# A two-layer diffusion trunk: score products spread over the gate stage, a parted gate store, late v gathers, early modulation sums

## The edit

Nine whole score rows are now placed in the gate stage instead of eight. The first stands in front of it, in the place of the warming matmuls, and the other eight are taken apart into 64 products, one behind each of the 64 gate groups. Of the last gate block, only the part for the first 16 of the 128 expert tiles (the first two chunks) is stored at once. The first seven blocks' share of these chunks is loaded while the last block is still being made; the small store and the last block's share follow, and the rest of the last block is stored behind them. In layer 1, the v gather and the sum of a group stand six groups behind its u gather and dot product, with ten weight windows instead of four. In the merge, the column sums and the first spread sum are ahead of unit 0.

```diff
@@ -1550,10 +1550,11 @@
                         for g in beside[n]:
                             turn_group(pe, b, tp, lambda t, n: b.y[:, t, n // 4, (n % 4) * P:(n % 4) * P + P], g, NQ,
                                        turned, lo_done, g)
-                    if n == 1 and l == 0:
+                    if n == 0 and l == 0:
                         for i in range(2):
                             last = sum_columns(pe, b, pc[:, i * KD:i * KD + KD], b.late_sums[:, 1 + i, :])
                         last.then_inc(columns, 1)
+                        sum_everywhere(pe, b, pg[:, :], b.late_sums[:, 0, 0:512]).then_inc(piece, 1)
                     if n == 2:
                         pe.wait_ge(lo_done, turn_groups(NB * 4, NQ))
                     if c >= 1 and j == 0:
@@ -1580,11 +1581,9 @@
                                 last = product(pe, acc[:, NQ + t, :], yhi[:, k, r], ylo[:, k, r],
                                                b.whi[:, n % b.spl, cs], b.wlo[:, n % b.low_spl, cs], k4 == 0, k4 == 3)
                     last.then_inc(multiplied, 1)
-                    if n < len(pieces):
-                        c = pieces[n]
-                        if n:
-                            pe.wait_ge(piece_kept, n)
-                        sum_everywhere(pe, b, pg[:, :], b.late_sums[:, 0, c * 512:c * 512 + 512]).then_inc(piece, 1)
+                    if n == 1 and pieces:
+                        pe.wait_ge(piece_kept, 1)
+                        sum_everywhere(pe, b, pg[:, :], b.late_sums[:, 0, 512:1024]).then_inc(piece, 1)
 
 
 def out_project(nc, b, a, l, landed, key_load, key_landed):
@@ -1829,7 +1828,7 @@
 AHEAD = ACTS - 2
 BESIDE_QUERIES = PH
 BESIDE_CHOICE = 11
-BESIDE_GATES = 8
+BESIDE_GATES = 9
 AFTER_KEYS = BESIDE_QUERIES + BESIDE_CHOICE
 AFTER_GATES = AFTER_KEYS + BESIDE_GATES
 assert AFTER_GATES <= AHEAD
@@ -1887,14 +1886,20 @@
 
     def score_whole(self, pe, out, e):
 
-        pe.wait_ge(self.row_in[e % U_RING], 16 * (e // U_RING + 1))
-        pe.wait_ge(self.full_made, 1)
-        if e >= 2:
-            pe.wait_ge(self.kept, e - 1)
         for k in range(KD):
-            last = pe.matmul(out, self.rows[:, e % U_RING, k * P:k * P + P], self.whole()[:, k, :], start=k == 0,
-                             stop=k == KD - 1)
-        last.then_inc(self.scored, 1)
+            self.score_step(pe, out, e, k)
+
+    def score_step(self, pe, out, e, k):
+
+        if k == 0:
+            pe.wait_ge(self.row_in[e % U_RING], 16 * (e // U_RING + 1))
+            pe.wait_ge(self.full_made, 1)
+            if e >= 2:
+                pe.wait_ge(self.kept, e - 1)
+        last = pe.matmul(out, self.rows[:, e % U_RING, k * P:k * P + P], self.whole()[:, k, :], start=k == 0,
+                         stop=k == KD - 1, skip_group_check=True)
+        if k == KD - 1:
+            last.then_inc(self.scored, 1)
 
     def score(self, pe, out, e):
 
@@ -2092,7 +2097,8 @@
 PART = SLOTS // DECISIONS
 GATHERS = DECISIONS * GROUPS
 GATHER_RING = 12
-WINDOWS = 4
+WINDOWS = 10
+BEHIND = 6
 
 WINDOW = 32
 HALF = 2 * WINDOW
@@ -2424,6 +2430,11 @@
                     for n in those:
                         if n + 2 < GATHERS:
                             spread_group(n + 2)
+                        if n >= BEHIND:
+                            sum_rows(n - BEHIND)
+
+                def sum_rows(n):
+
                         slot, (block, t) = n % GATHER_RING, divmod(TOGETHER * (n % GROUPS), W)
                         mine = [m for m in range(GATHERS) if TOGETHER * (m % GROUPS) // W == block]
                         pe.wait_ge(weighed, n + 1)
@@ -2462,12 +2473,23 @@
                         add_up(gathers(i, k))
                     turn_part(i)
                 add_up(last_gathers)
+                for n in range(GATHERS - BEHIND, GATHERS):
+                    sum_rows(n)
 
             @block.gpsimd
             def _(pool):
+                def index_of(n):
+                    return bass.IndirectOffsetOnAxis(ap=b.ids[:, n // GROUPS, n % GROUPS:n % GROUPS + 1], axis=0)
+
+                def gather_v(n):
+                    slot = n % GATHER_RING
+                    if n >= GATHER_RING:
+                        pool.wait_ge(summed, n - GATHER_RING + 1)
+                    pool.indirect_dma_start(out=v_ring[slot], out_offset=None, in_=a["peer_v"].rearrange("l n d -> (l n) d"),
+                                            in_offset=index_of(n)).then_inc(v_in[slot], 16)
+
                 for n in range(GATHERS):
                     slot = n % GATHER_RING
-                    index = bass.IndirectOffsetOnAxis(ap=b.ids[:, n // GROUPS, n % GROUPS:n % GROUPS + 1], axis=0)
                     if n % GROUPS == 0:
                         pool.wait_ge(ids_in, n // GROUPS + 1)
                     if n == 2:
@@ -2477,11 +2499,13 @@
                     if n >= GATHER_RING:
                         pool.wait_ge(dotted, n - GATHER_RING + 1)
                     pool.indirect_dma_start(out=u_ring[slot], out_offset=None, in_=a["peer_u"].rearrange("l n d -> (l n) d"),
-                                            in_offset=index).then_inc(u_in[slot], 16)
-                    if n >= GATHER_RING:
-                        pool.wait_ge(summed, n - GATHER_RING + 1)
-                    pool.indirect_dma_start(out=v_ring[slot], out_offset=None, in_=a["peer_v"].rearrange("l n d -> (l n) d"),
-                                            in_offset=index).then_inc(v_in[slot], 16)
+                                            in_offset=index_of(n)).then_inc(u_in[slot], 16)
+                    if n < 2:
+                        gather_v(n)
+                    if n >= BEHIND + 2:
+                        gather_v(n - BEHIND)
+                for n in range(GATHERS - BEHIND, GATHERS):
+                    gather_v(n)
 
 
 
@@ -2508,7 +2532,7 @@
         .then_inc(v_in[e % V_RING], 16)
 
 
-def spread_gates(nc, b, a, l, u, gates_out, v_in):
+def spread_gates(nc, b, a, l, u, gates_out, v_in, g_in):
 
 
     GROUP = 4
@@ -2522,7 +2546,7 @@
     first_by_pool = [g for g in range(NG) if g % 16 in (1, 5, 9)]
     first_by_dve = [g for g in range(NG) if g not in first_by_act and g not in first_by_pool]
 
-    after = [8 * j + 5 for j in range(BESIDE_GATES)]
+    assert NG == KD * (BESIDE_GATES - 1)
 
     R1, R1A, R1P, R2 = 3, 2, 2, 4
     with ExitStack() as ctx:
@@ -2560,13 +2584,28 @@
                     load_v(b, a, l, sp, e, v_in)
                 for block in range(GATE_BLOCKS):
                     i = block % GATE_BUFFERS
+                    if block < GATE_BLOCKS - 1:
+                        sp.wait_ge(stored, PER_BLOCK * (block + 1))
+                        sp.dma_start(b.gates[block], gate_buffer(b, i)).then_inc(gates_out[i], 16)
+                        u.load(sp, [AFTER_KEYS + U_RING + block])
+                        continue
+                    for j in range(GATE_BUFFERS):
+                        sp.wait_ge(gates_out[j], 16 * len(range(j, GATE_BLOCKS - 1, GATE_BUFFERS)))
+                    for chunk in range(CHUNKS):
+                        load_gates(b, sp, chunk, g_in, 0, GATE_BLOCKS - 1)
                     sp.wait_ge(stored, PER_BLOCK * (block + 1))
-                    sp.dma_start(b.gates[block], gate_buffer(b, i)).then_inc(gates_out[i], 16)
+                    sp.dma_start(b.gates[block][:, 0:CHUNKS * CHUNK, :], gate_buffer(b, i)[:, 0:CHUNKS * CHUNK, :])\
+                        .then_inc(gates_out[GATE_BUFFERS], 16)
+                    sp.wait_ge(gates_out[GATE_BUFFERS], 16)
+                    for chunk in range(CHUNKS):
+                        load_gates(b, sp, chunk, g_in, GATE_BLOCKS - 1, GATE_BLOCKS)
+                    sp.dma_start(b.gates[block][:, CHUNKS * CHUNK:, :], gate_buffer(b, i)[:, CHUNKS * CHUNK:, :])\
+                        .then_inc(gates_out[i], 16)
                     u.load(sp, [AFTER_KEYS + U_RING + block])
 
             @block.tensor
             def _(pe):
-                keep_warm(pe, b, ps[:, PS - 1, 0, 0:2 * P], 6)
+                u.score_whole(pe, pu[:, AFTER_KEYS % 2, 0:TOK], AFTER_KEYS)
                 for g in range(NG):
                     if g in first_by_act:
                         j = first_by_act.index(g)
@@ -2590,9 +2629,8 @@
                         last = pe.matmul(ps[:, pair % PS, g % 2, i * NK:i * NK + NK], two[:, i, :], one[:, i, :],
                                          start=True, stop=True, skip_group_check=True)
                     last.then_inc(summed, 1)
-                    if g in after:
-                        e = AFTER_KEYS + after.index(g)
-                        u.score_whole(pe, pu[:, e % 2, 0:TOK], e)
+                    e = AFTER_KEYS + 1 + g // KD
+                    u.score_step(pe, pu[:, e % 2, 0:TOK], e, g % KD)
 
             @block.scalar
             def _(act):
@@ -2617,6 +2655,7 @@
 
                 first_rows(0)
                 first_rows(1)
+                u.keep(act, pu[:, AFTER_KEYS % 2, 0:TOK], AFTER_KEYS)
```

(28 more changed lines are left out.)

## The program it belongs to

```python
def modulation(cond, w_mod_l, b_mod_l):
    m = jax.nn.silu(cond) @ w_mod_l + b_mod_l
    return jnp.split(m[:, None, :], 6, axis=-1)      # sh1, sc1, g1, sh2, sc2, g2

def merge_out(mg, ya, yb, yc, wbr_l, wout_l):
    g0, g1, g2 = jnp.split(jax.nn.sigmoid(mg), 3, axis=-1)
    y = g0 * (ya @ wbr_l[0]) + g1 * (yb @ wbr_l[1]) + g2 * (yc @ wbr_l[2])
    return y @ wout_l

def peer_block(xt, wq, subkeys, u_tab, v_tab):       # 8 heads, 128 x 128 = 16384 experts, 16 per head
    q = (xt @ wq).reshape(t, 8, 2, 128)
    s1 = einsum('thd,nd->thn', q[:, :, 0], subkeys[0]); s2 = einsum(..., q[:, :, 1], subkeys[1])
    v1, i1 = top_k(s1, 16); v2, i2 = top_k(s2, 16)
    sc, pos = top_k(all 256 sums v1 + v2, 16)
    ids = 128 * i1 + i2 at pos
    g = softmax(sc)
    a = gelu(einsum('thkd,td->thk', u_tab[ids], xt))
    return einsum('thk,thkd->td', g * a, v_tab[ids])

x = x + g1 * merge_out(...)
h2 = rms_norm(x, norm2_l) * (1 + sc2) + sh2
x = x + g2 * peer(h2, ...)
```

## The kernel as it stood

| what | value |
|---|---|
| median of 3 runs | 1889.17 us |
| the profiled execution | 1874.39 us |
| span of its slowest core (all cores 1842.6 to 1872.7) | 1872.7 us |
| TensorE busy (matmul) | 1645.0 us, 88% |
| VectorE busy | 1213.4 us, 65% |
| ScalarE busy | 751.8 us, 40% |
| GpSimd busy | 300.3 us, 16% |
| moved by DMA | 393.12 MB, mean 210 GB/s |

### Its profile

The page is one execution under the profiler, slowest core; times in us unless marked ns, Lnnn a source line. Parts: engine busy times, 40 slices in busy tenths (PEclk is TensorE's granted clock), DMA queues, the critical chain, the costliest instruction groups (busy, mean ns, idle before and its releaser), DMA issues. The chain is left out here.

```text
span 1872.7 us, 23842 instructions; the slowest of 8 cores (1842.6 to 1872.7 us)
## 1 busy us (share of the span) xinstructions
PE 1645.0 (88%) x8655; PEld 1337.0 (71%) x8655; DVE 1213.4 (65%) x2252; ACT 751.8 (40%) x1199; POOL 300.3 (16%) x275
## 2 busy tenths in 40 slices
PE   2789888988998998999999999999989988876765
PEld 2667667877997887998989999998768766652111
DVE  5576775675788653566666666665674567779844
ACT  1322644433225543444444444443443365552101
POOL 0150130002405520000000000000003220027660
PEclk9989978999999877999999999999999998998888
DMA  9675533863234556777777777764646435839995
GB/s 286 211 233 183 159 107 124 277 237 141 91 102 158 186 202 209 237 259 237 256 237 249 246 242 257 255 217 145 216 140 215 173 134 192 298 126 310 327 320 202
DMA packets 120189, 393.12 MB, mean 210 GB/s; under 512 B 18721, under 2 KB 46665, under 8 KB 106121
## 3 DMA queue, kind: packets, MB, share of 16 engines
q1 hardware_dynamic: 100729, 335.48, 53.4%
q0 software_dynamic: 15120, 55.06, 8.9%
q10 hardware_dynamic: 4224, 1.07, 0.4%
HBM read 371.95 MB, written 21.71 MB: 210 GB/s over the span
## 5 line engine op out<-in xcount | busy, mean ns | idle before, releaser
L1876 DVE TENSOR_TENSOR u_lo<-u_rows,u_hi 128x1024 fp32r<-128x1024 f32 x98 | 120.1, 1226 | 237.3 <-ACT u_hi L1869 237.3
L235 ACT ACTIVATE w_high<-w_raw 128x2048 fp32r<-128x2048 f32 x93 | 178.0, 1917 | 231.7 <-PE proj_acc L223 112.5
L245 DVE TENSOR_TENSOR w_low<-w_raw,w_high 128x2048 fp32r<-128x2048 f32 x90 | 210.8, 2351 | 88.2 <-ACT w_high L235 52.1
L221 PE MATMUL ps_act<-h_hi,u_hi 128*128 128x256 f32 x784 | 226.6, 289 | 0.0
L222 PE MATMUL ps_act<-h_lo,u_hi 128*128 128x256 f32 x784 | 224.2, 286 | 0.0
L223 PE MATMUL ps_act<-h_hi,u_lo 128*128 128x256 f32 x784 | 224.2, 286 | 0.0
L221 PE MATMUL expert_acc<-v_hi,w_hi 128*128 128x512 f32 x512 | 205.1, 401 | 9.7 <-DVE v_lo L2776 9.3
L222 PE MATMUL expert_acc<-v_lo,w_hi 128*128 128x512 f32 x512 | 202.4, 395 | 0.0
L223 PE MATMUL expert_acc<-v_hi,w_lo 128*128 128x512 f32 x512 | 201.4, 393 | 0.0
L1916 ACT ACTIVATE expert_acts<-ps_act 128x256 f32<-128x256 f32 x128 | 49.1, 384 | 372.8 <-PE ps_act L223 305.3
L2776 DVE TENSOR_TENSOR v_lo<-v_rows,v_hi 128x1024 fp32r<-128x1024 f32 x128 | 156.2, 1220 | 16.8 <-ACT v_hi L2744 16.8
(11 more groups left out here) (409 smaller groups left out, 3343.4 us busy)
## 6 DMA issues: line engine op xcount, KB each, us to landing
w_raw<-w_in_units_in SPq DMA_DIRECT2D x64, 1024.0 KB, 8.2
u_rows<-peer_u_turned_in SPq DMA_DIRECT2D x128, 512.0 KB, 4.5
v_rows<-peer_v_in SPq DMA_DIRECT2D x128, 512.0 KB, 4.9
w_raw<-w_mod_in SPq DMA_DIRECT2D x48, 512.0 KB, 5.7
w_raw<-gate_scratch SPq DMA_DIRECT2D x16, 1024.0 KB, 9.3
w_raw<-w_branch_units_in SPq DMA_DIRECT2D x12, 1024.0 KB, 6.4
gate_scratch<-w_raw SPq DMA_DIRECT2D x6, 2048.0 KB, 7.9
proj<-w_mod_in SPq DMA_DIRECT2D x16, 512.0 KB, 8.6
```

The costliest lines, as they stand in the source:

```text
L221: pe.matmul(out, ah, bh, start=first, stop=False, skip_group_check=True)
L235: act.activation(b.whi[:, n % b.spl, :], b.wraw[:, raw, :], ACT.Copy).then_inc(high, 1)
L245: dve.tensor_tensor(b.wlo[:, n % b.low_spl, :], b.wraw[:, (n + first) % RAW, :], b.whi[:, n % b.spl, :].bitcast(F32), ALU.subtract).then_i ...
L1876: eng.tensor_tensor(self.lo[:, e % 2, :], self.rows[:, e % U_RING, :], self.hi[:, e % 2, :].bitcast(F32), ALU.subtract).then_inc(self.low_ ...
```

## Expected

The prediction took TensorE to bound the gate stage and the DMA's pace the last stage. Gains of 2 + 5 + 4 + 2 = 13 us off 1889.17 us gave 1876 us, range 1865 to 1887.

## Measured

Faster: a run takes 1.2% less time than it did.

The kernel after took 1867.32 us (median of 4 runs, 1862.37 to 1869.20), and the kernel before, run again beside it, 1887.74 us (4 runs, 1882.27 to 1892.11). The ratio is 0.9882, with a 95% interval of 0.9857 to 0.9908: 20.4 us less. Some executions, up to 148 us longer, have all four cores of a die at a lower granted clock in the records; ratios and intervals leave those out, medians do not. The two profiled executions are much closer, 1868.57 against 1874.39 us, and the reason is in the granted clock: in the key stage ahead of the gates, whose code the change does not touch, the profiled execution of after had 0.81 and 0.90 where that of before had 1.00, and this stage took 135.6 us instead of 125.7 (middle of the cores).

A forecast was written before the change was run, and what follows sets the result against it.

The forecast's parts named there:

- the gate stage: Gate stage: spreading the score products evenly, with score matmuls in place of warming ones at its opening, was counted as 2 us.
- the join: From last gate product to first expert product: u rows 30 and 31 come about 5 us earlier, counted as 5 us.
- the merge: Merge: early sums fill TensorE's 3.20 us of idleness before its first product, overrunning it a little; counted as 4 us.
- the end of the gathers: Last stage: delaying v rows takes only the dot product, gelu and weights off the end; counted as 2 us.
- the limit of the gate stage: Gate stage: TensorE is the limit, busy 101.95 of 108 us, mostly at clock 0.81; at most 6.05 us to win.
- doubt about the small store's round trip: Before the experts: a small store and two small loads, each with its own round trip, stand ahead of rows 30 and 31.

## Review

### Why the prediction was right in its direction and wrong about the main cause

The prediction was 1876 us, range 1865 to 1887, as the sum of four gains: 2 us in the gate stage, 5 in the join to the experts, 4 in the merge, 2 at the end of the gathers, 13 in all. The kernel took 1867.32 us, 20.4 us less than before. That lies inside the range, but 8.7 us below the forecast, and not for the reasons given: one of the two smallest of the four gains turned out by far the largest.

**The main cause is the even spread of the score products over the gate stage.** Put alone into the kernel before, it took 1856.13 us where that kernel took 1882.17, a ratio of 0.9876 [0.9835, 0.9917], and shortened the stage from 104.2 to 90.5 us (from the warming matmuls to the last gate product, middle of the cores). With the products put back into bursts in the kernel after, and nothing else changed, the gate products took 98.7 us instead of 86.4.

**The step that failed is the limit of the gate stage.** The prediction said that TensorE sets it, busy 101.95 of 108 us at a clock of 0.81 for most of it, so that at most the 6.05 us of idleness could be won, and counted 2. That was read from the slowest core alone. Six of the eight cores had full clock, and there TensorE was idle for about 2 us in every 20, the stage took 104 us instead of 113, and its limit was the handing over between the engines. While TensorE ran a burst of 16 score records (3.6 us), VectorE met full rings of one-hot rows and stood still, 21.0 us in total and up to 3.2 us at once; afterwards TensorE waited for VectorE's rows, 12.1 us as its weight loads show it and 9.1 as its matmuls do. With the products spread, 2.2 us of such waits are left, all ahead of weight loads. That the rings are the link was shown by the kernel before with its bursts left in place and the rings widened from three and four slots to five and six: it too needed only 91.6 us on the cores with full clock, and the wait for VectorE's first_key rows was gone. So the term counted as 2 us measured 13.8 (105.6 to 91.8 us from the end of the key stage).

**What was right about the clock.** On a core at 0.81 TensorE is nearly the limit, and less can be won there: with the deeper rings the two cores at 0.81 took 106.4 and 104.2 us where the two of the kernel before took 113 and 112, so 6 to 8 us. That is about the 6.05 us that the prediction called the most, and still well over the 2 that it counted. In the Trainium skill, page "TensorE: Matmul & The Clock Gate", section "Seeing it yourself", a peak-current limiter at 13/16 of the clock, 0.8125, is described that takes all four cores of a die. The traces agree on the level, 0.81; on its reach they differ and decide, as in the gate stage of three profiles two cores of a die had it while the other two had 1.00.

**The join: 5 us predicted, 2.2 measured.** This is the way from the last gate product to the first expert product, where the prediction expected the u rows 5 us earlier. Its doubt about the small store's round trip was right. What was missed is where SyncE makes that wait: inside the gate stage, which no engine leaves before SyncE has issued its part. The small store, behind two loads of 896 KB, landed after 8.6 us, TensorE idled for 11.57 us, and its last two score rows ended only at 699.4 us; the second u row that the experts need was split right behind them. With the last block stored whole again in the kernel after, TensorE idled 2.0 us there, but that u row came later, and the join took 29.9 us instead of 27.6. Over all kernels it took 27.3 us with the store parted (mean of the four medians) and 29.5 with the store whole.

**The merge: 4 us predicted, 1.6 to 3.0 measured.** The prediction let the modulation sums fill a wait of 3.20 us ahead of the first product. The wait is filled, and the stretch of products at half clock is shorter, but the sums themselves now run partly at half clock: the column sums took 5.07 us in the kernel after (middle of the cores), 4.68 in the kernel before, and 3.63 when they were put back behind the first unit. With the sums put back alone the merge took 123.9 us against 122.3 in three kernels with the sums early; with two more kernels that have them late it is 125.3 against 122.3. The profiles of before and after show no gain (126.7 and 127.2 us), as the clock was lower in the later one. With a scatter of 2.6 us between kernels of the same merge, the size of this term is not settled.

**The end of the gathers: 2 us predicted, about 2 measured.** The last v rows are now followed by 1.05 us of sums and by no wait for weights; the dot product, gelu and weights have left the end, as predicted. The four kernels with v rows late took 2.2 us less for the gathers than the four with v rows together, but only 0.8 us less where all ran on one chip.

The opening score row cost about 1 us at most against the warming matmuls that it replaced: from the end of the keys to the last gate product it took 91.9 us with the spread alone and 91.8 to 93.1 with the score in front.

The four measured terms, 13.8 + 2.2 + 1.6 to 3.0 + 2.2, make 19.8 to 21.2 us, beside 20.4 in the times. That agreement is no proof of the small terms: with the spread alone the time already fell as much as with the whole change (ratio 0.9876 against 0.9882), so the times show nothing of the other three parts. One thing stays open: the spread alone won 15.6 us at least by its interval, and its stage shows 13.7. In the three profiles with bursts (the kernel before, the kernel after with the bursts put back, the kernel before with deeper rings), 6 of 24 cores ran the gate stage at 0.81; in five with the spread, none of 40. Each such pair held its slowest core up by 8 us or more. If the even pace keeps that clock away, it would explain the rest, but three pairs of cores are too few to show it, and with the spread alone one pair had the 0.81 early in the expert stage instead.

### What to carry to other kernels

Read a stage's limit on several cores before using it in a sum: the slowest core of one execution may run at a lower granted clock, which hides what the others wait for. If a burst of foreign work stands in a pipeline with short rings, compare its length with what the rings hold; either cut the work into pieces between the groups or deepen the rings, which took 13.7 and 12.6 us off the gate stage here, on cores with full clock. A wait put into an engine's program ahead of a common stage end is a wait for all engines, here of 11.57 us. To wait behind that end is worth a try; no run here did so with the small store.

### What the hardware showed that was not expected

A granted clock of 0.81 came for pairs of cores of one die, for 100 us and more at a time, and in different stages in different executions: cores 6 and 7 in the gate stage of the kernel before, cores 4 and 5 with the bursts put back, cores 0 and 1 with deeper rings, cores 4 and 5 at the start of the expert stage with the spread alone. Dense work did not bring it by itself: in the expert stage of the kernel before, from 800 to 900 us, TensorE was busy 100 of 100 us on all eight cores, at a clock of 1.00 on each. This stretch of the key stage shows the cost for the same code, first on the slowest core of before, then on that of after:

```profile
460.00:500.00 40.00, 40.00 (x293) 38.46 (x292) 25.14 (x159) 12.24 (x16) 18.30 (x4) 1.00 0.38 145
```

```profile
460.00:500.00 40.00, 40.00 (x254) 38.21 (x253) 26.35 (x177) 9.08 (x13) 17.45 (x4) 0.81 0.35 127
```

TensorE looks equally busy and does 254 records instead of 293. In the Trainium skill, page "Perfetto Trace Analysis", section "Matmul Optimizations", matmuls are said to be best executed back to back in batches. No run here bears that out: at a clock of 1.00 throughout, 64 small portions between other products gave 150 records in 20 us, batches of 16 gave 124 to 133 with the short rings and 151 to 153 with the deeper ones. What counted was that TensorE had no gaps.
